# Two expert stages of a transformer kernel: three experts fixed at the head of the weight ring in place of two

## The chip, the cores and the metric

The kernel runs on one core of one Trainium2 chip as one program. The time is the device time of one execution in microseconds; three executions were measured, and the median is given beside the lowest and the highest. One further execution was recorded by the hardware profiler, and all rows below come from that one. Engines are named as in the profile: PE is the matrix engine, DVE, ACT and POOL are the vector, scalar and GpSimd engines, SP only issues transfers. A `q` behind a name is the engine's instruction queue.

## The reference, cut to what matters

The program computes two blocks one after the other: two layers of attention with a mixture of experts behind each, and then two layers of retention, dilated attention, an mLSTM and a convolutional feed-forward. The change touches only the two mixtures of experts, which are this:

```python
def hier_moe(h, w_rg, b_rg, w_re, b_re, w_gate, w_up, w_down):
    pg = softmax(h @ w_rg + b_rg); g_sel = argmax(pg)              # 4 groups
    le_sel = (h @ w_re + b_re).reshape(n, 4, 8)[g_sel]             # 8 experts in the group
    top_p, top_i = top_k(softmax(le_sel), 2)
    gate_w = p_gsel * top_p / sum(top_p); experts = g_sel * 8 + top_i
    ...                                                            # tokens sorted by expert
    y_block = (silu(x @ w_gate[e]) * (x @ w_up[e])) @ w_down[e]
    return zeros.at[token].add(y * gate_w)
```

A token has 1024 values, an expert has three matrices of 1024 x 512, 1024 x 512 and 512 x 1024 in fp32 (6 MB together), and there are 32 experts. The first layer routes 768 tokens (256 of context, 512 of the sequence), the second only the 512 of the sequence. Each token goes to two experts.

## The kernel before

Each expert stage (`expert_stage`, tags `moe0` and `moe1`) streams the weights of all 32 experts once from memory and brings the tokens to them.

**Weights.** An expert is six pieces of 1 MB: four wide ones (gate and up, two halves each) and two for the way down. They pass through a ring of 18 places on the chip. Places 0 to 11 are tiles of their own, 12 to 14 lie in `P.h` (the normed tokens, feature by feature), 15 and 16 in `P.ahead`, where the first four token rows are laid out, and 17 is `late`, which holds the fifth row and the table from which the first tokens are found. SP issues all pieces in the order of `plan.order`, one queue; piece n from 18 on waits until the semaphore `used` says that the piece that had its place has been multiplied (L2188).

**Visits.** A visit is one pass of up to 64 tokens (32 in a small one) through one expert. PE runs `wide(s)` in two halves of two pieces each, then turns the hidden rows, then `down(s)` in two halves of one piece each. Each half counts `used` up by one. The stage has 41 visits in the first layer and 36 in the second. The experts are visited by their number of tokens: a rank is the place of an expert in the order by count, and SP reads from the tile `order` which expert a rank is (L1967). The last `FIXED` ranks are not ranked: they are experts 0 and 1, visited first, with 64 slots each, so that their 12 pieces can be fetched before the counts are known. Tokens that an expert's slots do not hold go through extra blocks at the end of the stage, each of which loads its expert's six pieces again.

**Routing.** Before the first visit, in this order: the logits are turned (PE L2281); each block of 128 tokens is turned to rows by PE (L2290), copied by ACT (L2401) and stored to memory by a DMA on ACT's queue (L2403), six blocks in the first layer and four in the second; DVE chooses two experts for each token; two matmuls give ranks and counts (L2298, L2299); DVE makes the table for the fixed experts, PE turns it to a list of tokens (L2305), DVE computes the order of the experts by count (`place_of` to `order`, L2537 to L2540) and then the list `first_token` (L2545). POOL gathers the tokens of the first two visits when all rows are stored (L1941). DVE meanwhile works out the slot of every token (`placed`, L2594). The slot table is a chain of 12 (or 8) matmuls (L2317); from it comes the token list of all later visits. POOL gathers tokens for two visits at a time (`gather_pair(m)`, L1941); `rows(1)` on PE turns the second pair (L2001).

**Order on PE around the change.** `rows(0)`, `wide(0)`, the slot table, `wide(1)`, then hidden rows 0, `rows(1)`, `down(0)`, hidden rows 1, `wide(2)`, `down(1)` and so on. ACT copies the first feature tile (`take_feats(0)`) once `placed` is there.

SP waits at these places: for `order` before piece 12, for all turned rows before piece 12, for the stored rows 0 to 3 before piece 15, and for the list of first tokens before piece 17.

Of the kernel before, what the change touches and what calls it, by code (L numbers as in the profile page):

```python
# [11 lines left out]
ALU = mybir.AluOpType  # L12
AX = mybir.AxisListType

PART = 128
# [1692 lines left out]
FIXED = 2  # L1708
# [131 lines left out]
class RouteInputs:  # L1840
# [14 lines left out]
    def start(self, sp):  # L1855
# [9 lines left out]
        self.weights.fetch_fixed(sp, range(self.weights.EARLY, FIXED * PIECES))  # L1865
# [38 lines left out]
def expert_stage(nc, A, K, P, l, first_tok, spans, weights):  # L1904
# [15 lines left out]
    with ExitStack() as ctx:  # L1920
# [54 lines left out]
        with ExitStack() as ctx:  # L1975
# [156 lines left out]
            first_hot, _ = carve(weights.late, 0, NT * FIXED, SLOTS)  # L2132
# [3 lines left out]
            first_place, first_unused = sb("first_place", [PART, NT, FIXED]), sb("first_unused", [PART, 1])  # L2136
# [140 lines left out]
            def _(pe):  # L2277
# [15 lines left out]
                for t in range(IN_AHEAD):  # L2293
                    row(t)
# [6 lines left out]
                for t in range(IN_AHEAD, NT):  # L2301
                    row(t)
                pe.wait_ge(first_made, 1)
                for t in range(NT):
                    last = nc.tensor.matmul(first_ps, first_hot[:, t * FIXED:(t + 1) * FIXED, :].rearrange("p e n -> p (e n)"), token[:, t:t + 1],  # L2305
                                            start=t == 0, stop=t == NT - 1)
# [48 lines left out]
                wide(0)  # L2355
                slot_table()
                wide(1)
# [38 lines left out]
            def _(act):  # L2396
# [43 lines left out]

                act.wait_ge(placed, 1)
                take_feats(0)
# [33 lines left out]
            def _(dve):  # L2476
# [36 lines left out]
                V.tensor_tensor(gap[:], top[:, 1, :], top[:, 0, :], ALU.subtract).then_inc(gap_ready, 1)  # L2513
                dve.wait_ge(group_expd, 1)
# [6 lines left out]

                dve.wait_ge(rank_ready, 1)
                link(V.memset(before[:, 0], 0.0))
                for t in range(NT):
                    link(V.tensor_tensor(before[:, t + 1], before[:, t], count_ps[:, t], ALU.add))
                counts = before[:, NT]
                link(V.tensor_tensor(ranks[:], rank_ps, before[:, 0:NT], ALU.add))

                link(V.scalar_tensor_tensor(first_place[:], ranks[:, :, 0:FIXED], 1.0, either[:, :, 0:FIXED], ALU.add, ALU.mult))
# [1462 lines left out]
```

## Time and profile before

| what | value |
|---|---|
| time, median of 3 (lowest to highest) | 3518.02 us (3506.28 to 3523.45) |
| the profiled execution's own time | 3515.21 us |
| its span, first to last instruction | 3513.4 us |
| PE busy | 3110.7 us (89%) |
| DVE busy | 1466.2 us (42%) |
| ACT busy | 761.6 us (22%) |
| POOL busy | 236.7 us (7%) |
| moved from and to memory | 675.09 MB, mean 192 GB/s |
| mean granted clock of PE | 0.938 |

The page of the profile divides the span into 40 slices and gives for each the bytes that the DMA engines moved. The two expert stages are the two stretches of slices with some 410 to 419 GB/s. The times in the rows below are microseconds from the span's start.

### The profile page before, as it was taken

The page shows a single profiled execution, that of the slowest core. Times are in us where ns is not written, and L with a number is a line of the kernel's source. Part 1 is how long each engine was busy: PE and PEld are TensorE (multiplying, and loading weights), DVE is VectorE, ACT ScalarE, POOL GpSimd, SP SyncE. Part 2 cuts the span into 40 slices and gives each one's busy share as a digit, 9 for nine tenths or more (in the row PEclk, how much of TensorE's full clock was granted, in tenths as well). Part 3 has the DMA queues.
Part 4 walks back from the last instruction along what each step waited for, and adds up shares of the span by engine and source line. Part 5 has one row for each costly group of instructions (what it writes and reads, how often), then busy time and mean ns, then how long its engine had stood idle before and what let it go on. Part 6 is the DMA issues. An engine that isn't in the chain of part 4 may idle for free. (4 is left out here: it accounts for less than half of the span.)

```text
span 3513.4 us, 49038 instructions
## 1 busy us (share of the span) xinstructions
PE 3110.7 (89%) x19227; PEld 2135.0 (61%) x19227; DVE 1466.2 (42%) x2575; ACT 761.6 (22%) x1477; POOL 236.7 (7%) x435
## 2 busy tenths in 40 slices
PE   6999999799887599978987749989999899899998
PEld 5734668343333498753333328857888687678886
DVE  4225564500000533851000026465555683655555
ACT  3013561311111301821111120142110211221101
POOL 0000040111111200001111120000000000000000
PEclk9999999799999699988998869999999998999998
DMA  7186833899999322359999963123343263123421
GB/s 257 47 300 189 192 43 110 320 411 419 419 419 405 126 83 56 79 198 403 419 419 418 419 243 121 49 67 84 96 119 90 41 100 58 49 73 96 126 71 54
DMA packets 351346, 675.09 MB, mean 192 GB/s; under 512 B 69651, under 2 KB 276596, under 8 KB 295735
## 3 DMA queue, kind: packets, MB, share of 16 engines
q1 hardware_dynamic: 335420, 635.42, 52.3%
q0 software_dynamic: 13664, 31.49, 2.4%
q10 hardware_dynamic: 2067, 5.48, 0.4%
q8 instruction: 135, 2.21, 0.3%
q14 instruction: 60, 0.49, 0.0%
HBM read 642.80 MB, written 45.09 MB: 196 GB/s over the span
## 5 line engine op out<-in xcount | busy, mean ns | idle before, releaser
L3806 ACT ACTIVATE ffn_mixed<-ffn_mixed 128x512 f32<-128x512 f32 x44 | 27.8, 632 | 394.2 <-DVE ffn_mixed L3727 394.2
L2052 DVE TENSOR_TENSOR moe0b_hidden<-moe0b_hidden,moe0b_wide_ps 64x512 f32<-64x512 f32 (+1 forms) x21 | 12.7, 603 | 234.1 <-ACT moe0b_hidden L2049 234.0
L2037 PE MATMUL moe0b_wide_ps<-moe_raw,moe0b_feats 128*64 128x512 f32 x208 | 97.6, 621 | 8.9 <-DMA moe_raw<-in_moe_w_up 7.7
L2052 DVE TENSOR_TENSOR moe1b_hidden<-moe1b_hidden,moe1b_wide_ps 64x512 f32<-64x512 f32 (+1 forms) x18 | 10.3, 573 | 221.6 <-ACT moe1b_hidden L2049 221.6
L2038 PE MATMUL moe0b_wide_ps<-moe_raw,moe0b_feats 128*64 128x512 f32 x208 | 97.7, 621 | 0.0
L3724 DVE TENSOR_SCALAR ffn_mixed<-ffn_gate_ps,all_cols 128x512 f32<-128x512 f32 x44 | 35.6, 810 | 145.7 <-PE ffn_up_ps L3656 141.1
L2052 DVE TENSOR_TENSOR moe1b_second<-moe1b_second,moe1b_wide_ps 64x512 f32<-64x512 f32 (+1 forms) x18 | 10.3, 573 | 204.3 <-ACT moe1b_second L2049 204.3
L2052 DVE TENSOR_TENSOR moe0b_second<-moe0b_second,moe0b_wide_ps 64x512 f32<-64x512 f32 (+1 forms) x20 | 12.2, 611 | 194.8 <-ACT moe0b_second L2049 194.8
L1507 DVE TENSOR_REDUCE attn_top<-attn_scores 128x1 f32<-128x768 f32 (+1 forms) x96 | 72.4, 776 | 38.0 <-PE attn_scores L1420 38.0
L1476 ACT ACTIVATE attn_probs_t<-attn_turned 128x512 f32<-128x512 f32 x112 | 63.4, 604 | 82.3 <-PE attn_turned L1434 82.3
L2237 POOL DMA_INDIRECT y_rows<-moe_outputs,moe_half_rows x48 | 47.9, 997 | 492.0 <-ACT moe_outputs L2439 480.4
L243 POOL CAST second_first_hi<-all_ahead 128x1024 fp32r<-128x1024 f32 x8 | 9.8, 1219 | 993.7 <-DMA all_ahead<-in_ffn_w_up 708.5
L2044 PE MATMUL moe0b_result_ps<-moe_raw,moe_outputs 128*64 128x512 f32 x160 | 74.8, 610 | 0.7 <-DMA moe_raw<-in_moe_w_down 0.7
L2045 PE MATMUL moe0b_result_ps<-moe_raw,moe_outputs 128*64 128x512 f32 x160 | 74.8, 610 | 0.0
L1467 ACT ACTIVATE l_cq<-attn_scores,attn_top 128x768 f32<-128x768 f32 (+1 forms) x96 | 71.7, 757 | 0.7 <-DVE attn_top L1507 0.7
L3727 DVE SCALAR_TENSOR_TENSOR ffn_mixed<-ffn_gate_ps,all_cols,ffn_mixed 128x511 f32<-128x511 f32 x88 | 65.9, 749 | 12.0 <-DVE ffn_mixed L3724 0.3
L3656 PE MATMUL ffn_gate_ps<-ffn_x_hi,ffn_w_hi 128*128 128x512 f32 x176 | 68.5, 389 | 0.0
L3656 PE MATMUL ffn_gate_ps<-ffn_x_lo,ffn_w_hi 128*128 128x512 f32 x176 | 68.5, 389 | 0.0
L3656 PE MATMUL ffn_gate_ps<-ffn_x_hi,ffn_w_lo 128*128 128x512 f32 x176 | 68.5, 389 | 0.0
L3656 PE MATMUL ffn_up_ps<-ffn_x_hi,ffn_w_hi 128*128 128x512 f32 x176 | 68.5, 389 | 0.0
L3656 PE MATMUL ffn_up_ps<-ffn_x_lo,ffn_w_hi 128*128 128x512 f32 x176 | 68.5, 389 | 0.0
L3656 PE MATMUL ffn_up_ps<-ffn_x_hi,ffn_w_lo 128*128 128x512 f32 x176 | 68.5, 389 | 0.0
(1008 smaller groups left out, 8769.6 us busy)
## 6 DMA issues: line engine op xcount, KB each, us to landing
moe_raw<-in_moe_w_gate SPq DMA_DIRECT2D x81, 1024.0 KB, 27.2
moe_raw<-in_moe_w_down SPq DMA_DIRECT2D x80, 1024.0 KB, 27.8
moe_raw<-in_moe_w_up SPq DMA_DIRECT2D x79, 1024.0 KB, 27.8
all_ahead<-in_ffn_w_up SPq DMA_DIRECT2D x88, 512.0 KB, 5.0
all_h<-in_moe_w_gate SPq DMA_DIRECT2D x26, 1024.0 KB, 27.1
all_h<-in_w_ada SPq DMA_DIRECT2D x23, 1024.0 KB, 6.4
all_h<-in_moe_w_down SPq DMA_DIRECT2D x21, 1024.0 KB, 27.7
ffn_down<-in_ffn_w_down SPq DMA_DIRECT2D x40, 512.0 KB, 3.6
```

Of the source, the lines that this page charges most:

```text
L1467: nc.scalar.activation(raised[k % LEAD][s][:, 0:t.keys], src[:, 0:t.keys], ACT.Exp, bias=column(top, k, s), scale=-1.0 if biased else 1.0, ...
L1476: nc.scalar.activation(probs_t[k % 2][:, at:end, :], turned[n % RING][:, 0:end - at, :], ACT.Copy).then_inc(turned_taken, 1)
L1507: V.tensor_reduce(column(top, k, s), scores[k % LEAD][s][:, 0:t.keys], AX.X, ALU.max, negate=True).then_inc(topped, 1)
L2037: nc.tensor.matmul(wide_ps[n][LOW, :], x[:, c, :], gate[:, at], start=c == 0, stop=c == DC - 1)
L2038: last = nc.tensor.matmul(wide_ps[n][HIGH, :], x[:, c, :], up[:, at], start=c == 0, stop=c == DC - 1)
L2044: nc.tensor.matmul(result_ps[n][LOW, :], columns[n][:, c, :], rows[:, at:at + BANK], start=c == 0, stop=c == EC - 1)
L2045: last = nc.tensor.matmul(result_ps[n][HIGH, :], columns[n][:, c, :], rows[:, at + BANK:at + D], start=c == 0, stop=c == EC - 1)
L2052: return nc.vector.tensor_tensor(hidden[n][HIGH, 0:cols], hidden[n][HIGH, 0:cols], wide_ps[n][HIGH, 0:cols], ALU.mult)
L2237: nc.gpsimd.indirect_dma_start(y_halves, bass.IndirectOffsetOnAxis(ap=half_rows[:, at:at + 1], axis=0), result[s % 2][:], None, bounds_che ...
L3656: last = nc.tensor.matmul(out[s][:], lhs_t, rhs, start=k == 0, stop=k == 3 * DC - 1)
L3724: V.tensor_scalar(mixed[s][:], gate_ps[s][:], col(taps + (FFN_CONV - 1) * FC), col(shift), ALU.mult, ALU.add).then_inc(conv_step, 1)
L3727: V.scalar_tensor_tensor(mixed[s][:, back:], gate_ps[s][:, 0:SEQ - back], col(taps + (FFN_CONV - 1 - back) * FC), mixed[s][:, back:], ALU. ...
```

## The change

`FIXED` becomes 3, so that experts 0, 1 and 2 are visited first and their 18 pieces are exactly the ring; the list of first tokens still covers the first two experts (`FIRST = 2`). SP issues pieces 12 to 17 without the order and waits for it only before piece 18. The six (or four) rows are turned by PE, copied and stored by ACT in one run, ahead of the two exponentials and the rank matmuls. DVE makes the list of first tokens before the order, and the gate weights after both. On PE the slot table comes after `wide(1)`. ACT copies the first features once the order is there, and waits for `placed` after that.

```diff
-FIXED = 2
+FIXED, FIRST = 3, 2
...
-        self.weights.fetch_fixed(sp, range(self.weights.EARLY, FIXED * PIECES))
+        self.weights.fetch_fixed(sp, range(self.weights.EARLY, self.plan.OWN - 1))
...
             def _(sp):
-                sp.wait_ge(order_ready, 1)
                 chosen_now = {}
-                for n in range(AHEAD, len(plan.order)):
+                for n in range(plan.OWN - 1, len(plan.order)):
+                    if n == AHEAD:
+                        sp.wait_ge(order_ready, 1)
                     if n == plan.OWN - 1:
                         sp.wait_ge(turned_ready, NT)
...
-                for t in range(IN_AHEAD):
+                for t in range(NT):
                     row(t)
                 pe.wait_ge(chosen_ready, 1)
...
-                for t in range(IN_AHEAD, NT):
-                    row(t)
                 pe.wait_ge(first_made, 1)
...
                 rows(0)
                 wide(0)
+                wide(1)
                 slot_table()
-                wide(1)
                 for s in range(1, N):
...
-                row(0)
-                row(1)
+                for t in range(NT):
+                    row(t)
                 act.wait_ge(group_ready, 1)
                 nc.scalar.activation(group_exp[:], group_exp[:], ACT.Exp).then_inc(group_expd, 1)
-                for t in range(2, IN_AHEAD):
-                    row(t)
                 act.wait_ge(gap_ready, 1)
                 nc.scalar.activation(gap[:], gap[:], ACT.Exp).then_inc(gap_expd, 1)
-                for t in range(IN_AHEAD, NT):
-                    row(t)
...
+                act.wait_ge(order_ready, 1)
+                take_feats(0)
                 act.wait_ge(placed, 1)
-                take_feats(0)
...
+                dve.wait_ge(first_slots, 1)
+                V.tensor_scalar(first_unused[:], first_ps, 0.0, UNUSED, ALU.is_equal, ALU.mult).then_inc(first_empty, 1)
+                dve.wait_ge(first_empty, 1)
+                V.scalar_tensor_tensor(first_token[:], first_ps, -1.0, first_unused[:], ALU.add, ALU.add).then_inc(first_taken, 1)
+
+                link(V.tensor_reduce(place_of[:], larger, AX.X, ALU.add))
...
+                V.tensor_copy(order[:], order_f[:]).then_inc(order_ready, 1)
+
                 dve.wait_ge(group_expd, 1)
                 link(V.tensor_reduce(group_mass[:], group_exp[:], AX.X, ALU.add))
```

PE in the first expert stage, at the first two visits; `moe0_raw4` to `moe0_raw7` are the wide pieces of the second visit, `slot_ps` is the slot table, `rows_in1` the second gathered pair. Rows of before have a minus, rows of now a plus:

```order
 L2037 MATMUL moe0b_wide_ps<-moe0_raw2,moe0b_feats0 64x512
 L2038 MATMUL moe0b_wide_ps<-moe0_raw3,moe0b_feats0 64x512
-L2317 MATMUL moe0b_slot_ps<-moe0_outputs,moe0b_second 128x64 x12
 L2037 MATMUL moe0b_wide_ps<-moe0_raw4,moe0b_feats0 64x512
 L2038 MATMUL moe0b_wide_ps<-moe0_raw5,moe0b_feats0 64x512
...
 L2037 MATMUL moe0b_wide_ps<-moe0_raw6,moe0b_feats0 64x512
 L2038 MATMUL moe0b_wide_ps<-moe0_raw7,moe0b_feats0 64x512
+L2316 MATMUL moe0b_slot_ps<-moe0_outputs,moe0b_second 128x64 x12
 L2007 MATMUL moe0b_columns_ps<-all_ident,moe0b_hidden0 128x64 x4
+L2001 MATMUL moe0b_feats_ps<-all_ident,moe0_rows_in1 128x128 x8
```

The slot table has moved from before the whole second wide pass to behind it, directly ahead of the hidden rows and of the turning of the second pair.

SP in the first expert stage, from the last pieces issued before the routing (`L558` ends the stage before, `L2173` begins the routing) to the first reading of the order (`TENSOR_LOAD moe_order`):

```order
 L1826 DMA moe_raw<-in_moe_w_up 128x2048
-L1826 DMA moe_raw<-in_moe_w_down 128x2048 x4
 L558 UNCONDITIONAL_BRANCH
 L2173 UNCONDITIONAL_BRANCH
-L1967 TENSOR_LOAD moe_order
...
-L1826 DMA all_h<-in_moe_w_gate 128x2048
...
+L1826 DMA all_h<-in_moe_w_down 128x2048 x3
+L1826 DMA all_ahead<-in_moe_w_down 128x2048 x2
+L1826 DMA moe_late<-in_moe_w_down 128x2048
+L1967 TENSOR_LOAD moe_order
```

The six pieces that go to `P.h`, `P.ahead` and `late` are now the down pieces of the three fixed experts and stand ahead of the first reading of the order.

DVE in the first expert stage, now, from the table for the first tokens (`moe_late`) to the gate weights:

```order
L2518 TENSOR_TENSOR moe_late<-moe_count,moe0b_first_place 128x768
L2522 SCALAR_TENSOR_TENSOR moe0b_hidden<-moe_outputs,moe_tie 128x32
L2523 TENSOR_TENSOR moe0b_feats<-moe0b_hidden 128x1024
L2526 TENSOR_SCALAR moe0b_first_unused<-moe0b_columns_ps 128x1
L2528 SCALAR_TENSOR_TENSOR moe_first_token<-moe0b_columns_ps,moe0b_first_unused 128x1
L2530 TENSOR_REDUCE moe0b_hidden<-moe0b_feats 128x32
...
L2533 CAST moe_order<-moe0b_order_f 32x1
L2536 TENSOR_REDUCE moe0b_group_mass<-moe0b_group_exp 128x6
...
L2541 TENSOR_TENSOR moe_weight<-moe_weight,moe0b_gap 128x6
```

The two rows for the first tokens stood behind the CAST of the order before; the five rows of the gate weights, of which the first and the last are shown, stood ahead of the counts.

## Rows read from the trace of the kernel before

**Rows 1.** The page: the span, and gigabytes a second in 40 equal slices.

```profile
span 3513.4 us, 49038 instructions
...
GB/s 257 47 300 189 192 43 110 320 411 419 419 419 405 126 83 56 79 198 403 419 419 418 419 243 121 49 67 84 96 119 90 41 100 58 49 73 96 126 71 54
```

**Rows 2.** Longest PE waits late in each stage: us, times, longest.

```profile
PE moe0b_wide_ps L2022 <- DMA moe_raw<-in_moe_w_up: 12.8, 6, 3.6
...
PE moe1b_wide_ps L2022 <- DMA moe_raw<-in_moe_w_up: 39.1, 14, 3.6
```

**Rows 3.** Windows, first stage: length, busy PE PEld DVE ACT POOL, clock, DMA share, GB/s.

```profile
667.00:672.00 5.00, 5.00 (x25) 1.45 (x21) 0.00 (x0) 0.00 (x0) 0.00 (x0) 1.00 0.57 177
672.00:694.00 22.00, 19.56 (x96) 9.54 (x96) 6.04 (x21) 3.57 (x6) 2.11 (x3) 0.84 1.01 414
694.00:720.00 26.00, 26.00 (x176) 10.28 (x172) 1.68 (x4) 4.17 (x7) 5.12 (x5) 1.00 0.98 372
740.00:1120.00 380.00, 341.74 (x2283) 140.09 (x2280) 24.16 (x60) 63.92 (x123) 47.47 (x47) 0.97 1.01 419
```

**Rows 4.** Timeline, first stage, SP issuing pieces 18, 26 and 28: start, duration.

```profile
668.78 0.33 SPq L1826 DMA_DIRECT2D moe_raw<-in_moe_w_gate  x1
...
690.68 0.33 SPq L1826 DMA_DIRECT2D moe_raw<-in_moe_w_gate  x1
...
698.29 0.33 SPq L1826 DMA_DIRECT2D all_h<-in_moe_w_gate  x1
```

**Rows 5.** Timeline, first stage: row stores, first tokens, first gather; idle before in brackets.

```profile
635.56 0.37 ACTq L2403 DMA_DIRECT2D h_rows<-all_ahead  x1
...
637.03 0.36 ACTq L2403 DMA_DIRECT2D h_rows<-all_ahead  x1
...
637.42 1.28 ACT L2408 ACT_TABLE_LOAD   x1 [0.42 <-ACT all_ahead L2401]
...
645.92 1.75 PE L2305 MATMUL moe0b_columns_ps<-moe_token,moe_late 128*128 128x1 f32 x12
...
647.15 0.33 ACTq L2403 DMA_DIRECT2D h_rows<-moe_rows_in  x1
...
649.25 0.16 DVE L2545 SCALAR_TENSOR_TENSOR moe_first_token<-moe0b_columns_ps,moe0b_first_unused 128x1 int32<-128x1 f32 x1
...
650.82 1.18 POOL L1941 DMA_INDIRECT moe_rows_in<-h_rows,moe_first_token  x1 [14.99 <-issue]
...
659.87 1.95 PE L2001 MATMUL moe0b_feats_ps<-all_ident,moe_rows_in 128*128 128x128 f32 x8 [12.20 <-DMA moe_rows_in<-h_rows,moe_first_token]
```

**Rows 6.** Landing times of the row stores (L2403), then of all token gathers (L1941).

```profile
DMA to landing us min/median/max: 2.6/2.7/6.7
...
DMA to landing us min/median/max: 6.8/9.0/10.7
```

**Rows 7.** Timeline, first stage, PE and POOL from slot table to second pair.

```profile
671.96 2.89 PE L2317 MATMUL moe0b_slot_ps<-moe_outputs,moe0b_second 128*128 128x64 f32 x24
...
676.60 1.10 POOL L1941 DMA_INDIRECT moe_rows_in<-h_rows,moe_pair_token  x1 [10.91 <-DVE moe_pair_token L2615]
...
681.80 0.69 PE L2007 MATMUL moe0b_columns_ps<-all_ident,moe0b_hidden 64*128 64x64 f32 x4
684.93 1.97 PE L2001 MATMUL moe0b_feats_ps<-all_ident,moe_rows_in 128*128 128x128 f32 x8 [2.44 <-DMA moe_rows_in<-h_rows,moe_pair_token]
```

**Rows 8.** Second stage: last row store, first gather, pieces 18 and 26, one window.

```profile
1571.79 0.33 ACTq L2403 DMA_DIRECT2D h_rows<-all_ahead  x1
...
1579.99 1.05 POOL L1941 DMA_INDIRECT moe_rows_in<-h_rows,moe_first_token  x1 [13.54 <-DVE moe_first_token L2545]
...
1597.43 0.33 SPq L1826 DMA_DIRECT2D moe_raw<-in_moe_w_gate  x1
...
1617.23 0.33 SPq L1826 DMA_DIRECT2D moe_q<-in_moe_w_down  x1
...
1600.00:1640.00 40.00, 37.46 (x184) 15.58 (x182) 7.11 (x25) 6.75 (x11) 5.20 (x5) 0.96 1.01 414
```

More of the change, by code:

```diff
@@ L2131, in expert_stage @@
             past, at = carve(hidden0, at, N_EXPERTS)
-            first_hot, _ = carve(weights.late, 0, NT * FIXED, SLOTS)
+            first_hot, _ = carve(weights.late, 0, NT * FIRST, SLOTS)
             logits_taken = passing("logits_taken")
@@ L2513, in _ @@
                 V.tensor_tensor(gap[:], top[:, 1, :], top[:, 0, :], ALU.subtract).then_inc(gap_ready, 1)
+                dve.wait_ge(rank_ready, 1)
+                link(V.memset(before[:, 0], 0.0))
+                for t in range(NT):
+                    link(V.tensor_tensor(before[:, t + 1], before[:, t], count_ps[:, t], ALU.add))
+                counts = before[:, NT]
+                link(V.tensor_tensor(ranks[:], rank_ps, before[:, 0:NT], ALU.add))
+                link(V.scalar_tensor_tensor(first_place[:], ranks[:, :, 0:FIRST], 1.0, either[:, :, 0:FIRST], ALU.add, ALU.mult))
+                V.tensor_tensor(first_hot, count[:, 1:SLOTS + 1].unsqueeze(1).to_broadcast([PART, NT * FIRST, SLOTS]),
+                                first_place[:].rearrange("p t e -> p (t e)").unsqueeze(2).to_broadcast([PART, NT * FIRST, SLOTS]),
+                                ALU.is_equal).then_inc(first_made, 1)
+                link(V.scalar_tensor_tensor(key[:], counts, float(E), inputs.tie[:], ALU.mult, ALU.add))
+                link(V.tensor_tensor(larger, key[:].unsqueeze(1).to_broadcast([PART, E, E]),
+                                     key[:].unsqueeze(2).to_broadcast([PART, E, E]), ALU.is_gt))
+                dve.wait_ge(first_slots, 1)
[3 more added lines that the diff above has]
+                link(V.tensor_reduce(place_of[:], larger, AX.X, ALU.add))
+                link(V.scalar_tensor_tensor(match[:], place_of[0:E, :], inputs.number[0:E, :], count[0:E, 0:E], ALU.is_equal, ALU.mult))
+                link(V.tensor_reduce(order_f[:], match[:], AX.X, ALU.add))
+                V.tensor_copy(order[:], order_f[:]).then_inc(order_ready, 1)
                 dve.wait_ge(group_expd, 1)
@@ L2520, in _ @@
                 link(V.tensor_tensor(weight[:, :, 1], weight[:, :, 0], gap[:], ALU.mult))
[L2522 to L2529, printed above, removed]
-                V.tensor_tensor(first_hot, count[:, 1:SLOTS + 1].unsqueeze(1).to_broadcast([PART, NT * FIXED, SLOTS]),
-                                first_place[:].rearrange("p t e -> p (t e)").unsqueeze(2).to_broadcast([PART, NT * FIXED, SLOTS]),
-                                ALU.is_equal).then_inc(first_made, 1)
-                link(V.scalar_tensor_tensor(key[:], counts, float(E), inputs.tie[:], ALU.mult, ALU.add))
-                link(V.tensor_tensor(larger, key[:].unsqueeze(1).to_broadcast([PART, E, E]),
-                                     key[:].unsqueeze(2).to_broadcast([PART, E, E]), ALU.is_gt))
-                link(V.tensor_reduce(place_of[:], larger, AX.X, ALU.add))
-                link(V.scalar_tensor_tensor(match[:], place_of[0:E, :], inputs.number[0:E, :], count[0:E, 0:E], ALU.is_equal, ALU.mult))
-                link(V.tensor_reduce(order_f[:], match[:], AX.X, ALU.add))
-                V.tensor_copy(order[:], order_f[:]).then_inc(order_ready, 1)
-                dve.wait_ge(first_slots, 1)
-                V.tensor_scalar(first_unused[:], first_ps, 0.0, UNUSED, ALU.is_equal, ALU.mult).then_inc(first_empty, 1)
-                dve.wait_ge(first_empty, 1)
-                V.scalar_tensor_tensor(first_token[:], first_ps, -1.0, first_unused[:], ALU.add, ALU.add).then_inc(first_taken, 1)
                 def room_at(out, ranks_of):
```

4 lines of the change are left out of this document (2 added, 2 removed).

## The prediction

> **What bounds the kernel now.** I read the page first, for where the bytes move [rows 1]: the two expert stages are the two plateaus of about 419 GB/s in a span of 3513.4 us, and the change touches nothing else. Then the waits of PE late in each stage [rows 2]: there PE waits for pieces of weights, again and again. So each stage ends when its last piece has come. A saving counts only if the stream of pieces starts sooner or pauses less, and a pause anywhere in the first half is paid in full at the end. The windows show where the stream pauses [rows 3]. It runs at 419 GB/s from 740 us on; at that rate a piece of 1.049 MB takes 2.5 us and a gather of 0.52 MB 1.25 us. In 667 to 672 us it runs at 177, since the ring is full and no piece has been used. In 694 to 720 us it runs at 372, since places come free late: (419 - 372)/419 x 26 = 2.9 us lost, and 414 in the 22 us before loses 0.3 more, 3.2 us in all. In the second stage 414 over 1600 to 1640 us is 0.5 us lost [rows 8].
>
> Next the issues of SP [rows 4]. Piece 18 goes out at 668.78 us, when the first half of `wide(0)` has been multiplied. Pieces 18 to 25 take the places of the eight wide pieces of visits 0 and 1. Piece 26 waits for the first half of `down(0)` and goes out at 690.68, 21.90 us after piece 18; in the second stage it is 19.80 us [rows 8]. This interval decides the case. In it the DMA has eight pieces and the second and third gather to move: 8 x 2.5 + 2 x 1.25 = 22.5 us. Before, that just fills it.
>
> Last the timeline, for what holds `down(0)` back [rows 7]. The slot table ends at 671.96 + 2.89 = 674.85. From it come the token list, and 1.75 us later POOL's gather of the second pair (676.60), whose rows reach PE at 684.93: 10.1 us after the table. `wide(1)` runs beside this gather, from 674.85 to 681.80, 6.95 us, and hides most of it: PE waits only 2.44.
>
> **The change part by part.**
>
> *Pieces 12 to 17 without the order.* They leave SP some 8 us sooner. Before, they waited for the order, which DVE had just ahead of the token list at 649.25 [rows 5]; now they wait for the turned rows, the last of which is stored at 642.9 by the next part, so turned by some 641. That alone gains nothing: with 18 pieces on the chip the ring is full, and piece 18 waits for `wide(0)` as before. The six pieces are no cheaper either; six landings move into idle time of the DMA, and the pause ahead of piece 18 becomes longer instead. What counts is when `wide(0)` starts.
>
> *The first gather.* It waits for the last stored row and the list of first tokens. Stores follow each other at 637.03 - 635.56 = 1.47 us while nothing comes between [rows 5]; the exponentials, with a table load of 1.28, and the rank matmuls come between now. In one run the sixth store goes out at 635.56 + 5 x 1.47 = 642.9 in place of 647.15. It lands 2.6 to 6.7 us later [rows 6], the slow end where weights move beside it, as they now will: 645.5 to 649.6. The token list needs the PE matmuls that end at 645.92 + 1.75 = 647.67, and two DVE operations of 0.16 to 0.17: 648.0, in place of 649.41, since it no longer stands behind the order. Before, the sixth row landed at 647.15 + 2.6 = 649.75 and POOL began 1.07 later, at 650.82. Now POOL begins between 648.0 + 1.07 = 649.1 and 649.6 + 1.07 = 650.7, that is 1.7 to 0.1 us sooner; I take 1.0. The gather itself took 9.05 us to PE, between many pieces, and will again (6.8 to 10.7 in rows 6). In the second stage the last store moves by the exponentials alone, about 1.4 us, to 1570.4; landing at the slow end it is there at 1577.1, and POOL begins at 1578.2 in place of 1579.99. I take 1.9, with the same four order instructions off the list's way.
>
> *Waits that are added.* ACT copies the first features only once the order is there: about 650, against features at 660, so nothing. PE's rank matmuls stand behind the last two rows in the first stage; a row is stored every 1.47 us, so this can hold the list up by one or two such steps at worst, 649.5 to 651, and it then stands level with the slow end of the store. In the second stage that order is unchanged.
>
> Both stages together gain 1.0 + 1.9 = 2.9 us at piece 18.
>
> The Trainium skill, page "DMA: Bandwidth & Descriptors", section "Queues, rings and completion order", says that each DMA engine takes turns between the queues that have work, a packet at a time. By that a store of 0.52 MB beside the weights costs its own 1.25 us once more, 2.6 + 1.25 = 3.9 (an estimate); the sixth row would land at 646.8, the list would decide, and the sum below would be 0.7 us smaller. Rows 6 show stores of 6.7 and so speak for the slower end; I keep the middle.
>
> *The slot table behind `wide(1)`.* It comes 6.95 us later by PE's order, and everything made from it does too: token list, second gather, `rows(1)`, `down(0)`, piece 26. Nothing hides that gather any more. Behind the table stand only hidden rows 0 (0.69), and DVE reaches the hidden values of visit 0 only after its wait for the table; both end inside the gather. PE's wait for the second pair grows from 2.44 to 2.44 + 6.95 = 9.4, about 1 us of it now at hidden rows 0. The interval from piece 18 to piece 26 becomes 21.90 + 6.95 = 28.85 us and 19.80 + 6.95 = 26.75, against 22.5 us of transfers: the DMA stands still for 6.35 and 4.25 us. `placed` comes about 1 us later, behind the five small operations of the gate weights (0.16 to 0.2 us each, like the list's); PE asks for the table 6 us later than before, so that costs nothing.
>
> *After piece 26.* Pieces 26 and 27 are 5.0 us of transfers, and piece 28 waits for the first half of `wide(2)`. Before, it came 698.29 - 690.68 = 7.61 us behind piece 26; with the DMA empty that is a second pause, of up to 2.6. About 1 us of the 7.61 was SP reading the order, which it now has for that expert: I take 1.6 for each stage.
>
> *The other order of visits.* One more single expert stands ahead of the first double one, so places come free a phase earlier around pieces 34 to 39. I let this, and the backlog that the first pauses leave, undo all that before lost there (3.2 and 0.5 us); undoing nothing is the other bound.
>
> *Tokens.* Expert 2 loses its rank and has 64 slots. The reference's own inputs send it 41 tokens in the first layer and 58 in the second, so no extra block arises and the count of visits stays 41 and 36.
>
> Sum: first stage 6.35 + 1.6 - 3.2 - 1.0 = +3.75; second 4.25 + 1.6 - 0.5 - 1.9 = +3.45; together +7.2 us. On the profiled execution (3515.21: its span and 1.8 around it) that is 3522.4; it lies 2.8 below the median of the runs shown, 3518.02, from which I predict 3525.
>
> **The rivals.**
>
> *The early start wins.* If the second pair is gathered in 6.8 us with the DMA half idle, and the pauses are made up by transfers that would have come anyway, only the gain at piece 18 and the old losses count: -2.9 - 3.7 = -6.6 us, 3511. With first gathers of 6.8 in place of 9.05 as well, -11, 3507. For it: the DMA is empty sooner, and short landings exist [rows 6]. Against it: eight pieces are queued just when the second gather is issued, as before.
>
> *The early weights crowd out the tokens.* Pieces 12 to 16 now move while the last rows are stored and the first tokens gathered. With stores of 6.7 and gathers of 10.7 us the first gather reaches PE at 650.7 + 10.7 = 661.4 in place of 659.87, 1.5 late, and in the second stage at 1578.2 + 10.7 = 1588.9, 0.1 late; the second gather, 8.3 before, takes 2.4 more. With nothing of the old losses undone: 6.35 + 2.4 + 1.6 + 1.5 and 4.25 + 2.4 + 1.6 + 0.1 = +20, 3538. It decides once both landings exceed 10 us. Against it: the median gather of 9.0 was already taken at full load.
>
> *The third expert overflows.* If expert 2 had over 64 tokens, its six pieces would be loaded once more at the end: 15 us of transfers and about as much again for gather, passes and store in a row, some 30 us, 3548. The counts speak against it.
>
> **How the numbers follow.** Forecast 0.57, early start 0.25, crowding 0.13, overflow or something unseen 0.05. The forecast's own range is +2 to +12, 3520 to 3530: the pauses with and without the old losses, the start between its bounds. The range to hold 8 in 10 reaches from the early start's far end, 3507, to crowding, 3538. Runs of this kernel differ by 0.5%, about 17.6 us, and less than that cannot be told from no change. Faster by more needs more than the whole early start: 0.04. Slower by more: most of crowding, and the overflow: 0.11. Within: 0.85.
>
> **What the changed profile would show.** Right: piece 18 out 1 to 2 us sooner; PE waiting 8 to 9 us for the second pair at `rows(1)`, under 3 before; a hole of 4 to 6 us in the stream behind piece 25 and a smaller one behind piece 27; then 419 GB/s to the end of a stage that ends 3 to 4 us later. The table's matmuls would wait for nothing. Wrong: if the stream has no hole between pieces 25 and 26, or if PE does not wait for weights late in the stage, the sum has no ground; if piece 18 is 4 us or more sooner, contention at the first gather was overrated.

## The result, and the profile after

The changed kernel takes 3535.02 us (median of 5, 3533.04 to 3544.6) against 3518.02: ratio 1.0068, 95% interval 1.0049 to 1.0087. It is slower by some 24 us (17 to 31; the medians shown differ by 17.0); I had forecast +7 and given a chance of 0.11 to a loss of over 0.5%. The profiled execution is the slowest of the five, and not all of its 29.3 us more of span lie in the expert stages.

I count each stage from its first transfer (SP, L1856; 612.37 us before) to POOL's first pick of results (L2273 before, L2274 now; 1152.54 before). The first stage took 540.17 us before and now 1166.85 - 617.15 = 549.70; the second 520.02 before and 531.78 now. That is +9.53 and +11.76, 21.3 us together. The rest lies between and after the stages; a second profile of the changed kernel (below) has +8.68 and +10.95 in a span of 3534.9.

The page of after, which answers to [rows 1]; the plateaus are as high as they were:

```profile
span 3542.7 us, 49018 instructions
...
GB/s 255 44 292 196 191 42 109 280 413 419 419 419 411 135 72 63 82 215 320 419 419 418 419 282 113 60 66 72 99 126 84 36 107 60 37 84 95 118 77 54
```

The timeline of the first stage, SP: its first transfer, pieces 12 to 14, 15 and 16, 17, then 18 and 26 (against [rows 4]):

```profile
617.15 0.38 SPq L1856 DMA_DIRECT2D moe_w_route<-in_moe_w_rg  x1
...
645.84 1.31 SPq L1826 DMA_DIRECT2D all_h<-in_moe_w_down  x3
647.45 1.27 SPq L1826 DMA_DIRECT2D all_ahead<-in_moe_w_down  x2
655.05 0.33 SPq L1826 DMA_DIRECT2D moe_late<-in_moe_w_down  x1
678.12 0.36 SPq L1826 DMA_DIRECT2D moe_raw<-in_moe_w_gate  x1
...
706.25 2.05 SPq L1826 DMA_DIRECT2D all_h<-in_moe_w_down  x2
```

Piece 18 goes out 60.97 us after the stage's start, 56.41 before: 4.6 late, where I had it 1.0 early. From there to piece 26 it is 28.13 us, 21.90 before; I had 28.85.

Row stores, first tokens and first gather (against [rows 5]), and behind them the landing times of this stage's stores:

```profile
640.34 0.37 ACTq L2402 DMA_DIRECT2D h_rows<-all_ahead  x1
...
646.12 0.35 ACTq L2402 DMA_DIRECT2D h_rows<-moe_late  x1
...
647.64 0.33 ACTq L2402 DMA_DIRECT2D h_rows<-moe_rows_in  x1
...
651.63 0.16 DVE L2528 SCALAR_TENSOR_TENSOR moe_first_token<-moe0b_columns_ps,moe0b_first_unused 128x1 int32<-128x1 f32 x1
...
659.70 1.18 POOL L1941 DMA_INDIRECT moe_rows_in<-h_rows,moe_first_token  x1 [19.09 <-issue]
...
668.41 1.94 PE L2001 MATMUL moe0b_feats_ps<-all_ident,moe_rows_in 128*128 128x128 f32 x8 [17.08 <-DMA moe_rows_in<-h_rows,moe_first_token]
```

```profile
DMA to landing us min/median/max: 2.7/2.7/11.0
```

The last store leaves 7.3 us after the first (11.6 before), and the operation that writes the list of first tokens begins 11.3 after it (13.7 before). Both came sooner, as forecast. But that store takes 11.0 us to land, and POOL starts 8.1 us after that operation. Pieces 12 to 16 left in the same three microseconds as the last two stores. The next rows show the DMA queues while the last two stores wait (q1 is SP's with the weights, q10 ACT's with the stores; packets, MB, busy share). First 647.0 to 650.0 us, where q10 has no row because it moved nothing, though a store had left at 646.12:

```profile
q1 hardware_dynamic: 94, 0.77, 81.5%
```

Then 650.5 to 657.0 us:

```profile
q1 hardware_dynamic: 248, 1.77, 64.6%
q10 hardware_dynamic: 254, 0.97, 36.5%
```

So the stores first stand still for 3 us, and weights move. Then both queues get nearly the same number of packets through, 248 and 254, but one of weights carries 7.1 KB on the mean and one of a store 3.8. So the stores move 0.97 MB in 6.5 us, 149 GB/s, and the weights 272.

The windows of this stage (columns as in [rows 3]):

```profile
666.00:677.00 11.00, 7.41 (x26) 3.37 (x28) 3.40 (x18) 1.02 (x1) 4.89 (x8) 0.58 0.02 9
677.00:690.00 13.00, 13.00 (x72) 5.84 (x68) 0.00 (x0) 1.87 (x2) 0.00 (x0) 1.00 0.85 334
690.00:697.00 7.00, 0.86 (x6) 0.55 (x4) 5.95 (x21) 0.97 (x2) 2.09 (x2) 0.66 1.01 419
697.00:706.00 9.00, 5.25 (x16) 2.58 (x18) 0.00 (x0) 1.02 (x1) 0.00 (x0) 0.50 0.53 214
706.00:720.00 14.00, 14.00 (x68) 5.08 (x66) 0.99 (x3) 2.52 (x5) 2.04 (x2) 1.00 0.90 321
745.00:1120.00 375.00, 339.25 (x2240) 137.98 (x2234) 23.46 (x59) 63.16 (x122) 48.40 (x48) 0.96 1.01 419
```

The stream stands still for 11 us ahead of piece 18 (2.9 lost there before). Between pieces 18 and 26 it loses (419 - 334)/419 x 13 + (419 - 214)/419 x 9 = 7.0 us, forecast 6.35, and behind piece 26 (419 - 321)/419 x 14 = 3.3. From 745 us on it runs at 419 as before.

Slot table to second pair (against [rows 7]), then the same in the second stage with its first gather, pieces 18 and 26 (against [rows 8]):

```profile
687.23 2.89 PE L2316 MATMUL moe0b_slot_ps<-moe_outputs,moe0b_second 128*128 128x64 f32 x24
...
691.84 0.74 PE L2007 MATMUL moe0b_columns_ps<-all_ident,moe0b_hidden 64*128 64x64 f32 x4 [1.72 <-DVE moe0b_hidden L2052]
700.75 1.97 PE L2001 MATMUL moe0b_feats_ps<-all_ident,moe_rows_in 128*128 128x128 f32 x8 [8.17 <-DMA moe_rows_in<-h_rows,moe_pair_token]
...
1598.08 1.04 POOL L1941 DMA_INDIRECT moe_rows_in<-h_rows,moe_first_token  x1 [16.66 <-DMA h_rows<-all_ahead]
...
1616.21 0.35 SPq L1826 DMA_DIRECT2D moe_raw<-in_moe_w_gate  x1
...
1638.37 1.97 PE L2001 MATMUL moe1b_feats_ps<-all_ident,moe_rows_in 128*128 128x128 f32 x8 [8.44 <-DMA moe_rows_in<-h_rows,moe_pair_token]
...
1643.99 2.45 SPq L1826 DMA_DIRECT2D all_h<-in_moe_w_down  x2
```

The second stage starts at 1563.81; piece 18 goes out at +52.40 (48.46 before), piece 26 another 27.78 later (19.80 before).

Not all of the lateness of piece 18 is the gather's. `rows(0)` begins 51.26 and 42.58 us into the stages, 47.50 and 39.80 before: 3.8 and 2.8 later. Another 0.9 and 0.7 us is SP: piece 18 now belongs to the first ranked expert, and SP reads the order for it only after its wait for the place. Before, piece 18 left 0.2 us after the eighth pair of matmuls of `wide(0)`, now 1.1 and 0.9 after it. This is the reading, which begins at 677.1 us in the first stage:

```profile
L1967 SPq TENSOR_LOAD <-moe_order x2: 282/390/497, 677.1 to 683.9; - x2
```

PE waits for the second pair 8.17 and 8.44 us, and 1.7 more ahead of it at the hidden rows.

### The profile page after: what moved, and what is told of

It reads as the page before. It is cut to its first block and busy times, and to the rows that moved or that the text cites. A ratio compares the mean times of both kernels' runs of the same rounds, so it can differ in the third digit from the quotient of the medians.

```text
span 3542.7 us, 49018 instructions
## 1 busy us (share of the span) xinstructions
PE 3119.0 (88%) x19227; PEld 2135.9 (60%) x19227; DVE 1466.0 (41%) x2575; ACT 761.1 (21%) x1477; POOL 236.2 (7%) x435
## 2 busy tenths in 40 slices
DMA packets 351346, 675.09 MB, mean 191 GB/s; under 512 B 69651, under 2 KB 276596, under 8 KB 295735
## 5 line engine op out<-in xcount | busy, mean ns | idle before, releaser
L3802 ACT ACTIVATE ffn_mixed<-ffn_mixed 128x512 f32<-128x512 f32 x44 | 27.8, 632 | 393.3 <-DVE ffn_mixed L3723 393.3
L2037 PE MATMUL moe0b_wide_ps<-moe_raw,moe0b_feats 128*64 128x512 f32 x160 | 75.6, 623 | 10.8 <-DMA moe_raw<-in_moe_w_up 9.6
L2052 DVE TENSOR_TENSOR moe1b_second<-moe1b_second,moe1b_wide_ps 64x256 f32<-64x256 f32 (+1 forms) x18 | 9.8, 543 | 181.2 <-ACT moe1b_second L2049 181.2
L2038 PE MATMUL moe0b_wide_ps<-moe_raw,moe0b_feats 128*64 128x512 f32 x160 | 75.7, 623 | 0.0
L2037 PE MATMUL moe0b_wide_ps<-moe_raw,moe0b_second 128*64 128x512 f32 x152 | 69.8, 607 | 4.6 <-DMA moe_raw<-in_moe_w_up 4.6
L2038 PE MATMUL moe0b_wide_ps<-moe_raw,moe0b_second 128*64 128x512 f32 x152 | 69.9, 608 | 0.0
## 6 DMA issues: line engine op xcount, KB each, us to landing
all_h<-in_moe_w_down SPq DMA_DIRECT2D x28, 1024.0 KB, 27.7
```

The costliest lines, as they stand in the source:

```text
L2037: nc.tensor.matmul(wide_ps[n][LOW, :], x[:, c, :], gate[:, at], start=c == 0, stop=c == DC - 1)
L2038: last = nc.tensor.matmul(wide_ps[n][HIGH, :], x[:, c, :], up[:, at], start=c == 0, stop=c == DC - 1)
L2052: return nc.vector.tensor_tensor(hidden[n][HIGH, 0:cols], hidden[n][HIGH, 0:cols], wide_ps[n][HIGH, 0:cols], ALU.mult)
L3802: nc.scalar.activation(mixed[s][:], mixed[s][:], ACT.Silu).then_inc(silu_ready, 1)
```

## Experiments

My theory from the two traces: two losses that add. The early pieces crowd out the row stores, so the first gather is late (piece 18 +4.6 and +3.9); and the slot table behind `wide(1)` makes the second gather late (+6.2 and +8.0 up to piece 26). Rivals: the third fixed expert and its order of visits cost the time; the stores crowd each other; the second gather is slow wherever the table stands.

All results in one table. "Stream" is the mean GB/s in the 95 us from 15 us after the stage's start, by the windows. Two numbers are the first and the second stage; 18 and 18-26 are the issue of piece 18 and the time to piece 26 in us. The last four columns are from one profiled execution of each kernel; in e1 and e7 that execution took 8.7 and 15.6 us more than the median of its kernel.

| kernel | ratio to before (95%) | 18 | 18-26 | stream | stage |
|---|---|---|---|---|---|
| before | 1 | 56.4 / 48.5 | 21.9 / 19.8 | 343 / 379 | 540.2 / 520.0 |
| changed | 1.0068 (1.0049 to 1.0087) | 61.0 / 52.4 | 28.1 / 27.8 | 305 / 324 | 549.7 / 531.8 |
| e11 changed, again | 1.0063 (1.0047 to 1.0079) | 60.9 / 53.1 | 28.0 / 28.0 | 308 / 322 | 548.9 / 531.0 |
| e1 table back | 1.0025 (1.0013 to 1.0038) | 61.0 / 55.5 | 18.3 / 19.7 | 337 / 350 | 542.6 / 527.7 |
| e2 pieces after rows | 1.0016 (1.0004 to 1.0028) | 54.5 / 46.6 | 28.0 / 27.7 | 334 / 357 | 542.5 / 524.3 |
| e3 both | 0.9987 (0.9975 to 0.9999) | 54.5 / 46.4 | 18.3 / 19.2 | 366 / 388 | 535.6 / 517.9 |
| e4 before, table late | 1.0040 (1.0027 to 1.0053) | 56.2 / 48.6 | 29.7 / 28.1 | 319 / 348 | 546.7 / 527.3 |
| e5 at gather's issue | 0.9999 (0.9988 to 1.0011) | 53.8 / 46.7 | 18.3 / 20.4 | 369 / 386 | 535.9 / 518.9 |
| e6 two fixed | 0.9985 (0.9975 to 0.9995) | 49.6 / 44.8 | 19.6 / 20.2 | 374 / 393 | 535.9 / 516.9 |
| e7 three early | 1.0021 (1.0009 to 1.0032) | 63.1 / 55.4 | 21.7 / 19.4 | 326 / 350 | 545.1 / 527.7 |
| e8 after the order | 0.9995 (0.9985 to 1.0006) | 53.7 / 45.9 | 21.2 / 20.4 | 367 / 391 | 536.4 / 518.3 |
| e9 gather landed | 0.9993 (0.9983 to 1.0004) | 50.6 / 42.1 | 18.6 / 21.4 | 361 / 387 | 538.4 / 519.1 |
| e10 one early | 1.0002 (0.9990 to 1.0014) | 57.6 / 49.6 | 17.9 / 19.3 | 352 / 373 | 539.1 / 521.3 |

**e1, the table ahead of `wide(1)` again.**

```diff
                 wide(0)
+                slot_table()
                 wide(1)
-                slot_table()
```

> The changed kernel with one thing undone: on PE the slot table stands ahead of wide(1) again, as before. My theory has two losses, a late first gather (piece 18 goes out 4.6 and 3.9 us later after the stage's start than before) and a late second gather (from piece 18 to piece 26 it takes 28.1 and 27.8 us in place of 21.9 and 19.8). By it this kernel keeps the first and loses the second: piece 18 still 61 and 52 us into its stage, the interval back to 22 (21 to 24), PE waiting under 4 us for the second pair, and the time 14 us below the changed kernel, some 0.2 to 0.3% above the kernel before. Rival A, the other order of visits or the third fixed expert itself costs the time: nothing changes, still 0.7% above. Rival B, the second gather is slow because eight pieces lie queued in front of it, wherever the table stands: the interval stays at 26 or more, and the time falls by under 4 us.

Both rivals fall: the time drops by 0.4% of before, PE's wait and the interval go back. Piece 18 of the second stage is a miss, 55.5 in place of 52: there the last store took 13.5 us to land, 11.7 in the changed kernel. This is e1, pieces 18 and 26 and the second pair:

```profile
673.19 0.36 SPq L1826 DMA_DIRECT2D moe_raw<-in_moe_w_gate  x1
...
688.47 1.16 PE L2001 MATMUL moe0b_feats_ps<-all_ident,moe_rows_in 128*128 128x128 f32 x8 [2.50 <-DMA moe_rows_in<-h_rows,moe_pair_token]
...
691.53 2.05 SPq L1826 DMA_DIRECT2D all_h<-in_moe_w_down  x2
```

The interval is 18.3 and 19.7, shorter than the 21 I had as its lower end. In the first stage that has two reasons: piece 18 itself leaves 0.9 later after its matmuls, and before, `rows(1)` and the first half of `down(0)` ran at a granted clock of 0.5 (684.9 to 690.3 us, `rows(1)` 1.97 us), here at 1.0 (1.16).

**e2, pieces 12 to 17 only when all rows are stored.** In SP's code, ahead of piece 12:

```diff
                         sp.wait_ge(turned_ready, NT)
+                        for m in range(NT):
+                            sp.wait_ge(rows_out[m], 16)
```

> The changed kernel with one wait more: SP issues piece 12 only when all rows of the stage are stored. If the early pieces crowd out the row stores (my theory), the last row lands 3 to 4 us after its issue in place of 11 to 12, POOL's first gather starts 6 to 8 us sooner than in the changed kernel (some 35 to 37 us into the first stage, 28 to 29 into the second, against 42.6 and 34.3), piece 18 goes out at 55 and 46, and the time is 10 to 16 us below the changed kernel, 0.2 to 0.4% above the kernel before; the interval from piece 18 to piece 26 stays near 28. Rival: the stores crowd each other because all six leave in one run. Then the last still lands 9 to 12 us after its issue, piece 18 comes no sooner than at 60 and 51, and the time stays within 4 us of the changed kernel or rises.

The theory holds. In e2 the gather, the rows on PE and the landing times of the first stage's stores are:

```profile
646.06 1.18 POOL L1941 DMA_INDIRECT moe_rows_in<-h_rows,moe_first_token  x1 [12.16 <-DVE moe_first_token L2530]
...
655.58 1.94 PE L2001 MATMUL moe0b_feats_ps<-all_ident,moe_rows_in 128*128 128x128 f32 x8 [10.97 <-DMA moe_rows_in<-h_rows,moe_first_token]
```

```profile
DMA to landing us min/median/max: 2.6/2.7/2.7
```

The stores of one run land in 2.6 to 2.7 us, so they don't crowd each other, and POOL waits for the list. In the second stage the slowest takes 6.8, against 11.7 in the changed kernel; there the tail of pieces 0 to 11 still moves beside them, as in the kernel before (6.7), and the 3 to 4 that I had for both stages is a miss there. The gain against the changed kernel, 1.0068 - 1.0016 = 0.52%, some 18 us, is a little more than the 10 to 16 I had.

**e3, both undone.**

> Both at once: the slot table ahead of wide(1) again, and piece 12 only when all rows are stored. What is left of the change is the run of rows, the list of first tokens ahead of the order, and the third fixed expert. If the two losses are all there is and they add, piece 18 goes out at 55 and 46 us into the stages, 1 to 2 us sooner than before, the interval is back at 20 to 22, and the time is 0 to 8 us below the kernel before (ratio 0.998 to 1.000). By the rival that the order of visits costs something, it stays 0.2% or more above the kernel before.

The losses add within their intervals (0.43 and 0.52% alone, 0.81% together), and what is left is a small gain: 0.9987, inside the range. The interval of 18.3 and 19.2 us is a little under the 20 I had.

**e4, the kernel before with the late table alone.** (In the kernel before, `slot_table()` moved below `wide(1)`.)

> The kernel before with one part of the change alone: the slot table behind wide(1). Theory: piece 18 where it was (56.4 and 48.5 us into the stages), PE waiting 8 to 9 us for the second pair, the interval from piece 18 to piece 26 up by 6 to 8 us in each stage, and the time up by 10 to 15 us, 0.3 to 0.45%. Rival: the late table costs only in the changed kernel, because there the DMA is empty when piece 18 goes out; here the six pieces that came late fill the hole, and the time rises by under 5 us.

As the theory had it (the interval grows by 7.8 and 8.3 us); the rival falls. PE's wait at the second pair:

```profile
695.30 1.97 PE L2001 MATMUL moe0b_feats_ps<-all_ident,moe_rows_in 128*128 128x128 f32 x8 [8.96 <-DMA moe_rows_in<-h_rows,moe_pair_token]
```

**e5 to e10** have the table ahead of `wide(1)` and vary only when pieces 12 to 17 go, e6 also `FIXED`.

**e5**, held until POOL has issued the first gather:

```diff
                         sp.wait_ge(turned_ready, NT)
+                        sp.wait_ge(first_asked, 1)
...
                 gather_first()
+                pool.sem_inc(first_asked, 1)
```

> The changed kernel with the slot table ahead of wide(1) again, and with pieces 12 to 17 held until POOL has issued the first gather, so that stores and gather go ahead of all six. Theory: a transfer waits for whatever was issued ahead of it; in the kernel with both losses undone the gather still took 8.6 to 9 us because the six pieces were ahead of it. Here it should land in 3 to 5 us, and piece 18 should go out at 48 to 51 us (first stage) and 40 to 43 (second), 4 to 6 sooner than there. What the time does tells two readings apart. If the stage ends as much sooner as piece 18 goes out, the time falls by 8 to 11 us against that kernel (0.9960 to 0.9965 of before). If only holes in the stream count, the six pieces still stand in front of piece 18 and the stream merely loses its pause ahead of it: 1 to 3 us per stage, 0.9970 to 0.9985. I expect the second. If the gather takes 8 us or more even so, the queue theory is wrong and the gather is slow of itself.

A miss, and not a test of what I meant. SP's first piece left 0.1 us ahead of the gather's own row, so the pieces did go first. The time, 0.9999, fits neither reading:

```profile
649.93 1.28 SPq L1826 DMA_DIRECT2D all_h<-in_moe_w_down  x3
...
650.06 1.18 POOL L1941 DMA_INDIRECT moe_rows_in<-h_rows,moe_first_token  x1 [12.19 <-DVE moe_first_token L2530]
```

Its landing time:

```profile
DMA to landing us min/median/max: 9.5/9.5/9.5
```

**e6**, `FIXED, FIRST = 2, 2`; SP's wait for the order then stands at piece 12.

> Two experts fixed, as before, with the slot table ahead of wide(1) and pieces 12 to 17 behind the order, as before; what is left of the change is the run of rows, the list of first tokens ahead of the order, the gate weights behind it, and the first features taken at the order. So it is the kernel before with the rows and the list alone moved. Theory: the first gather starts at 35.6 and 28.5 us into the stages (38.5 and 31.0 before), ahead of the pieces, lands in 3 to 6, and piece 18 goes out 4 to 7 us sooner than before; the time is 4 to 9 us below before (0.9975 to 0.999). Rival: the third fixed expert is what makes the gain of the kernel with both losses undone (0.9987); then this one is level with before, 0.9995 to 1.0005.

The rival falls: without the third fixed expert the gain is the same (0.9985). Here the gather starts 646.22, the first piece leaves 648.06, and the gather lands in 4.9 us:

```profile
646.22 1.18 POOL L1941 DMA_INDIRECT moe_rows_in<-h_rows,moe_first_token  x1 [12.20 <-DVE moe_first_token L2528]
...
651.27 1.95 PE L2001 MATMUL moe0b_feats_ps<-all_ident,moe_rows_in 128*128 128x128 f32 x8 [6.52 <-DMA moe_rows_in<-h_rows,moe_first_token]
```

Piece 18 goes out 6.8 and 3.7 us sooner than before, where I had 4 to 7. That is 4.9 and 1.6 us sooner than in e3, and yet the stages end within 1 us of e3's.

**e7**, pieces 15 and 16 held for all six rows (`range(IN_AHEAD)` becomes `range(NT)` there).

> The changed kernel with the slot table ahead of wide(1) again, and only pieces 12 to 14 early in the first stage: 15 and 16 wait for all six stored rows. The size of the crowding should follow what lies ahead. Five early pieces made the last store land 11.0 us after its issue, none 2.7. If a store waits for the bytes issued ahead of it, three pieces (7.5 us, issued 1.8 before it) give 6 to 8.5, POOL's first gather starts near 38 to 40 in place of 42.6, and piece 18 goes out at 56.5 to 58.5 in the first stage; the second stage is as in the changed kernel (52 to 56), since there 15 and 16 waited for all rows already. The time lies 3 to 4 us below the kernel with the table back alone (1.0025 of before), at 1.001 to 1.002. If stores and pieces share evenly, the landing hardly depends on how many pieces lie ahead, and stays at 10 to 11.

A miss on the size. Three early pieces make the last store as late as five, 11.5 us; the two pieces that e7 holds back had left only with the last store, not ahead of it. **e10** gives the third point: piece 12 alone early.

```diff
+                    if n == plan.OWN:
+                        for m in range(NT):
+                            sp.wait_ge(rows_out[m], 16)
```

> The changed kernel with the slot table ahead of wide(1) again; only piece 12 goes early, 13 to 17 wait for all stored rows. One piece ahead of the last stores instead of three (those gave a landing of 11.0 to 11.5 us in the first stage, none gave 2.7). If a store waits for the bytes ahead of it, the last store lands 4 to 6 us after its issue, POOL's first gather starts at 35.6 to 37.5, and the time is that of the kernel whose pieces all wait, 0.998 to 1.000 of before. If any weights at all beside the stores make them slow, it lands after 9 us or more, the gather starts at 40 or later, and the time is 1.001 to 1.002.

Between the two expectations: 7.4 us. Last store's landing in the first stage with one early piece (e10), then with three (e7):

```profile
DMA to landing us min/median/max: 2.7/2.7/7.4
```

```profile
DMA to landing us min/median/max: 2.7/2.7/11.5
```

So neither "the bytes ahead" nor "any weights at all" is right. In e10 the stores stand still too, for some 3.5 us; from 643.0 to 646.5 us only the queue of weights has a row:

```profile
q1 hardware_dynamic: 97, 0.79, 77.5%
```

By then most of the one piece is through, and the stores go on nearly alone. With three or five pieces they go on by turns with the weights. That explains the three landings; what makes the queue of stores stand still when pieces start to move beside it, no run here shows.

**e8**, SP waits for the order ahead of piece 12, with three fixed (`n == AHEAD` becomes `n == plan.OWN - 1`).

> The changed kernel with the slot table ahead of wide(1) again, and with SP waiting for the order before piece 12, as before; the third expert stays fixed. It differs from the kernel with two fixed experts in that alone, and tells what knowing all 18 pieces and the other order of visits are worth. By my prediction's own step, issuing pieces 12 to 17 without the order gains nothing: this kernel should be no slower than the one whose pieces wait for the stored rows (0.9987 of before), and by the queue theory 0 to 5 us faster, as the first gather is then issued ahead of the pieces (landing 3 to 6 us, piece 18 at 48 to 52 and 40 to 45). Rival: the early pieces fill idle time that is lost here, and it is 3 to 6 us slower than that kernel, level with before.

The interval overlaps that of e3, so no difference in time is shown. Piece 18 at 53.7 and 45.9 is a miss: the pieces left in the middle of the gather's issue (in the first stage 649.28 us, between 648.47 and 649.65), and it landed in 8.0 us.

**e9**, held until the gather has landed (`sp.wait_ge(gathered[0], 16)`).

> The changed kernel with the slot table ahead of wide(1) again, and pieces 12 to 17 held until the first gather has landed (the kernel that held them until the gather was issued let them go within 0.1 us of it, and the gather still took 9 us). Theory: a gather with nothing beside it takes 4 to 5 us (4.9 in the kernel with two fixed experts, where it was ahead by 0.7 us), so piece 18 goes out at 48 to 50 us (first stage) and 40 to 43 (second), 4 to 6 sooner than in the kernel whose pieces wait for the stored rows (54.5 and 46.4). If the stage ends when the stream of all pieces ends, this gains nothing: the six pieces start 6 to 7 us later than there and stand ahead of piece 18; stage ends within 2 us of it (535.6 and 517.9), time 0.998 to 1.0005 of before. If piece 18 by itself decides, the stages end 4 to 6 us sooner and the time is 0.995 to 0.997.

The first reading holds, though the first stage ends 2.7 us later and not within 2. Gather beside nothing, and piece 18:

```profile
DMA to landing us min/median/max: 5.1/5.1/5.1
```

```profile
663.38 0.36 SPq L1826 DMA_DIRECT2D moe_raw<-in_moe_w_gate  x1
```

Piece 18 is out 3.9 and 4.3 us sooner than in e3, and the stages end 2.7 and 1.2 us later; pieces 12 to 17 start later there (40.8 us into the first stage against 33.2). What a stage's end follows is the time that the stream has lost: 95 x (343 - 305)/419 = 8.6 us more in the changed kernel's first stage and 95 x (379 - 324)/419 = 12.5 in the second, against ends 9.5 and 11.8 later; for e3 5.2 and 2.0 less, against 4.5 and 2.1. Over the whole table the two agree within 2.8 us; the worst is e6's first stage, 7.0 less against an end 4.2 sooner.

**e11**, the changed kernel once more.

> The changed kernel as it is, once more beside these two, because its one profiled execution was the slowest of its five runs. The two losses should be there again at their size: piece 18 at 59 to 62 us into the first stage and 52 to 56 into the second, the interval to piece 26 at 27.5 to 29, and 1.005 to 1.0085 of before. If the late piece 18 of the first profile was a single bad execution, it is at 55 to 57 and 47 to 49 here, and the time within 1.004.

Both losses are there again at their size.

## Why the prediction was wrong

*What bounds the kernel.* Right. Each pause of the stream in the first 110 us of a stage came out at its end, within 2.8 us; e1 to e4 and e9 show it. The sharper form is e9's: the pause counts, not the issue of piece 18 as such.

*The first gather: the step that failed.* I had it 1.0 and 1.9 us sooner; piece 18 came 4.6 and 3.9 later, an error of 11.4 us in a sum of 7.2, where the stages missed the sum by 14.1; 1.6 of it belongs to the next paragraph. The working for list and stores was right in kind: with the pieces out of the way (e2) piece 18 is 1.96 and 1.84 us sooner than before. What was wrong is the bound "It lands 2.6 to 6.7 us later [rows 6], the slow end where weights move beside it". 6.7 was the largest landing in the kernel before, taken as the worst that weights beside a store can do. In its first stage no weights moved beside a store (all landed in 2.6 to 2.7). The 6.7 is from the second stage, where only the tail of pieces 0 to 11 was beside the stores: from 1566.0 to 1569.5 us 185 packets of weights moved and none of a store, though the first store left at 1566.1; from 1570 to 1575 it was 521 packets of stores and 26 of weights. Five new pieces (three in the second stage) issued among the last stores were not in those rows. They made it 11.0 and 11.7.

*A term left out.* The prediction says of some 1 us of reading the order that SP "now has" it for the expert of piece 28. That reading did not go away; it went ahead of piece 18, behind its wait, and costs 0.9 and 0.7 us there, in all kernels with three fixed experts whose rows I compared (e1, e3, e8).

*Turn-taking.* The Trainium skill, "DMA: Bandwidth & Descriptors", section "Queues, rings and completion order", has each DMA engine take turns between queues by the packet. The trace agrees from 650.5 us on (248 packets of weights, 254 of stores), but the estimate I drew from it, 3.9 us, is far from the 11.0 measured: I had given both queues equal bytes and forgotten the store waiting ahead. Two stores of 0.52 MB at 149 GB/s are 7.0 us (an estimate). The 3 us before, in which the stores got no turn at all, no rule of mine had.

*"That alone gains nothing."* The step on pieces 12 to 17 was right about the gain: e8 and e9, which issue them 3 and 8 us later than e3 in the first stage, are not measurably slower in time, though e9's stages end 2.7 and 1.2 us later. It left out the cost: e1 against e3, 0.38% of the time.

*The slot table.* Right. Forecast: interval 28.85 and 26.75, PE's wait 9.4 with 1 of it at the hidden rows. Measured: 28.13 and 27.78; 8.17 + 1.72 and 8.44 + 1.7. Alone it costs 1.0040, and 6.5 + 7.3 us of stage (e4).

*The second pause and the old losses.* Forecast +1.6 - 3.2 = -1.6 and +1.6 - 0.5 = +1.1. In the terms of the sum, which counts the interval beyond 22.5 us of transfers (now 5.6 and 5.3, forecast 6.35 and 4.25), what is left is 9.53 - 4.56 - 5.63 = -0.7 and 11.76 - 3.94 - 5.28 = +2.5: off by 0.9 and 1.4. The pause behind piece 26 itself was 3.3 in the first stage and not 1.6, so two errors cancel there in part. The 22.5 itself is some 0.5 too high: it takes 0.52 MB for a gather, and POOL's queue moved 0.83 MB for both in that interval before.

*The third expert, the order of visits, overflow.* No more bytes: 675.09 MB as before. No gain in time is shown: e8 and e6 differ in the third expert alone, and e8 is the slower one, 0.9995 against 0.9985, with intervals that overlap. The reading of the order ahead of piece 18 is a small cost that comes with it.

*The rivals.* "The early weights crowd out the tokens" is what happened, and its 3538 is near 3535, but by half for the wrong reason: of its 20 us only 1.6 were at the first gather, where 8.5 went (with SP's reading of the order in it), and 4.8 in slower second gathers. These took 691.87 to 700.75 = 8.88 us from POOL to PE, 8.33 before [rows 7]. The condition I gave was met by the stores alone (11.0 and 11.7); the first gather took 8.6, and no gather over 10.1.

*What beats both.* e6 (0.9985) and e3 (0.9987) are the change without its two losses: rows in one run, list ahead of the order. Medians 3508.08 and 3507.20 us, some 0.8% below the changed kernel. The third fixed expert isn't needed for it.

## What to carry to other kernels

Moving a big transfer into an idle stretch is not free when a small one on the critical path runs there: ask which packets share the queues' turns, and take its landing from a row with the same load, not from the slowest row at hand. List the signs of being wrong in both directions: mine had piece 18 much too early, and nothing for too late. In a kernel bound by a stream, add up the time for which the stream stands still; an earlier issue behind the same backlog gains nothing. Before a producer is moved behind other work, look at what that work was hiding.

## What the runs showed of the hardware

Two queues with work got nearly equal numbers of packets, 248 and 254 in 6.5 us (247 and 252 in e7, 648.5 to 655.0), and so unequal bytes: 272 GB/s for the queue with 7.1 KB packets and 149 for the one with 3.8 KB. Before that, when the pieces began to move, the queue of stores got no packet for 3 us (647.0 to 650.0; 3.5 us in e10). In the first stage a store of 0.52 MB landed in 2.6 to 2.7 us alone, 7.4 beside one early 1 MB piece and 11.0 to 11.5 beside three or five. In the second stage it was at most 6.3 to 7.2 us beside the tail of pieces 0 to 11 alone, 8.6 with one early piece as well (e10) and 11.7 to 13.6 with three. A signal set behind POOL's gather in program order let SP issue 0.1 us before the gather's own row began (e5).

The clock did not make piece 18 late in the first stage. PE began `rows(0)` at a granted clock of 0.5 in both kernels, the lower of its two levels (1.2 GHz); the mean up to the issue of piece 18 was 0.60 before and 0.65 now, and the first eight pairs of matmuls of `wide(0)` ended 8.6 us after `rows(0)` began, 8.7 before.
